# Respacing the steps of an attention head between projection granules, and hinting a loop's branch

## The diff under test

The steps of one head are placed at new granule numbers. With i counted from the head's scores, before and after:

| step | engine | before | after |
|---|---|---|---|
| scores | PE | 0 | 0 |
| mask, maxima | DVE | 0 | 1 |
| exponentials | ACT | 0 | 2 |
| factors | DVE | 2 | 3 |
| transposes | DVE | 3 to 6 | 4 to 7 |
| high and low parts of the probabilities | ACT, DVE | 7 | 8 |
| product with the values | PE | 9 | 10 |
| gating | DVE | 9 | 11 |
| high part of the result | ACT | 9 | 12 |
| low part of the result | DVE | 10 | 13 |

The heads still start ten granules apart. ACT takes the ZC chunk out of PSUM at step 99 for step 96, with a wait of its own for the last head's product with the values, whose operand lies in the same buffer (`tok_b`). The transposes of the convolution's input start at step 99 for step 97, behind a wait for the last gating. On PE, the loop over the groups is built with a hint on its back edge.

```diff
@@ -82,8 +82,9 @@
 ZA, KV, Q, H, CG, ZC, BG = range(CH)
 PAIR = (1, 0, 1, 0, 1, 0, 2)
 
-I_S, I_T, I_V, PERIOD = 57, 60, 66, 10
-I_U = CH * GC - 15
+I_S, I_M, I_E, I_P, I_T, I_V, I_O, PERIOD = 57, 58, 59, 60, 61, 67, 68, 10
+I_U = CH * GC - 13
+I_Z = I_O + PERIOD * (GQA - 1) + 1
 TQ = 32
 NQ = P // TQ
 CP = 16
@@ -630,7 +631,7 @@
                                 act.activation(v_strips(v_parts, 0, 0), v_strips(tok_b, 0, 1), ACT.Copy
                                                ).then_inc(v_h.sem, 1)
                     for r in range(GQA):
-                        if i == I_S + PERIOD * r:
+                        if i == I_E + PERIOD * r:
                             act.wait_ge(neg_v.sem, neg_v.at(g, 2 * r + 2))
                             act.activation(ec[:, :, 0:NC], sc[:, :, :], ACT.Exp, scale=SCALE)
                             for t in range(TT):
@@ -647,14 +648,15 @@
                                                ).then_inc(pt_h.sem, 1)
                             act.activation(p_hi[:, :, :, :], p_t[:, :, 0:2, :], ACT.Copy
                                            ).then_inc(pt_h.sem, 1)
-                        if i == I_V + PERIOD * r:
+                        if i == I_O + PERIOD * r + 1:
                             act.wait_ge(o_in.sem, o_in.at(g, r + 1))
                             act.activation(mix_hi[:, bass.ds(g * 4 + r, 1), :].rearrange("p a t -> p (a t)"),
                                            att[:, :], ACT.Copy).then_inc(o_hi.sem, 1)
                     if i == GC * (H + 1):
                         act.wait_ge(q_in.sem, q_in.at(g, 1))
                         evacuate(tok_a, ACT.Copy, H, g, h_tok)
-                    if i == GC * (ZC + 1):
+                    if i == I_Z:
+                        act.wait_ge(o_ps.sem, o_ps.at(g, GQA))
                         evacuate(tok_b, ACT.Silu, ZC, g, zc_tok)
                     split(PRO + i + AHEAD, g)
 
@@ -865,7 +867,7 @@
                                 low(v_strips(v_parts, 1, 0), v_strips(tok_b, 0, 1),
                                     v_strips(v_parts, 0, 0), v_l.sem)
                     for r in range(GQA):
-                        if i == I_S + PERIOD * r:
+                        if i == I_M + PERIOD * r:
                             diagonal = causal[:, :].rearrange("p (a k) -> p a k", a=1).to_broadcast([P, 2, P])
                             both = bank[4][:, 0:2 * (CP + P)].rearrange("p (b k) -> p b k", b=2)[:, :, CP:]
                             dve.wait_ge(s_ps.sem, s_ps.at(g, 2 * r + 1))
@@ -894,7 +896,7 @@
                             dve.tensor_tensor(sc[:, :, :], sc[:, :, :], c_max[:, :].rearrange(
                                 "p (t a) -> p t a", a=1).to_broadcast([P, TT, NC]), ALU.subtract
                                 ).then_inc(neg_v.sem, 1)
-                        if i == I_S + PERIOD * r + 2:
+                        if i == I_P + PERIOD * r:
                             dve.wait_ge(exp_in.sem, exp_in.at(g, r + 1))
                             dve.tensor_reduce(s_sum[:, :, 0], ec[:, :, 0:NC], AX.X, ALU.add
                                               ).then_inc(rcp_v.sem, 1)
@@ -932,12 +934,12 @@
                             low(pc_s[rows, :], pc_t[rows, :], pc_s[0:TQ, :], pt_l.sem)
                             dve.wait_ge(pt_h.sem, pt_h.at(g, 3 * r + 3))
                             low(p_lo[:, :, 0:2, :], p_t[:, :, 0:2, :], p_hi[:, :, :, :], pt_l.sem)
-                        if i == I_V + PERIOD * r:
+                        if i == I_O + PERIOD * r:
                             dve.wait_ge(o_ps.sem, o_ps.at(g, r + 1))
                             dve.wait_ge(z_in.sem, z_in.at(g, 1))
                             dve.tensor_tensor(att[:, :], bank[6][:, 0:T], z_t[:, r, :], ALU.mult
                                               ).then_inc(o_in.sem, 1)
-                        if i == I_V + PERIOD * r + 1:
+                        if i == I_O + PERIOD * r + 2:
                             dve.wait_ge(o_hi.sem, o_hi.at(g, r + 1))
                             at = bass.ds(g * 4 + r, 1)
                             low(mix_lo[:, at, :].rearrange("p a t -> p (a t)"), att[:, :],
@@ -950,6 +952,7 @@
                                               ALU.mult).then_inc(u_tok.sem, 1)
                     if i == I_U:
                         dve.wait_ge(u_tok.sem, u_tok.at(g, 2))
+                        dve.wait_ge(o_in.sem, o_in.at(g, GQA))
                     if I_U <= i < I_U + NQ:
                         last = features(z_t, blocks_of(tok_a), i - I_U)
                     if i == I_U + NQ - 1:
@@ -1254,7 +1257,7 @@
                 if i == GC * BG:
                     pe.wait_ge(exp_in.sem, exp_in.at(g, GQA))
 
-            with pe.Fori(0, NKV) as g:
+            with nc.Fori(0, NKV, engines=(pe.engine,), hint_back_edge=True) as g:
                 for c in range(CH):
                     chunk_granules(PRO + c * GC, g, TURN, xt_hi, xt_lo, PAIR[c],
                                    lambda j, c=c: group_steps(g, c * GC + j))
```

## The computation

```python
D_MODEL, SEQ = 4096, 256          # 16 heads of 128, 4 key/value groups, W_CONV = 2048
proj = einsum('btd,df->btf', x, w_in)
h, bg, cg, z_conv, q, k_cmp, v_cmp, k_slc, v_slc, k_win, v_win, z_att, gate_logits = split(proj)
y_conv = bg * conv3_causal(cg * h) * silu(z_conv)
# attention: three branches (compressed, selected, window), each a softmax(q k) v
o = g0 * o_cmp + g1 * o_slc + g2 * o_win          # g = sigmoid(gate_logits)
y_att = o * silu(z_att)
out = einsum('btf,fd->btd', concat([y_conv, y_att]), w_out)
return layer_norm(2**0.25 * x + out, ln_g, ln_b)
```

## The kernel as it stood

| | |
|---|---|
| time, median of 3 executions | 1768.74 us (1765.51 to 1769.12) |
| profiled execution, its own time | 1773.03 us |
| profiled execution, span | 1771.4 us |
| PE busy | 1742.8 us (98%) |
| DVE busy | 1210.7 us (68%) |
| ACT busy | 789.4 us (45%) |
| mean granted clock of PE | 0.994 |

### Its profile

One profiled execution on the slowest core, in us unless ns is written; L12 is line 12 of the kernel. 1 busy time (PEld: TensorE's weight loads), 2 busy tenths in 40 slices (PEclk: granted clock), 3 DMA queues, 4 the chain that ended last, 5 costly groups with the idle time before them and its releaser, 6 DMA issues.

```text
span 1771.4 us, 24149 instructions
## 1 busy us (share of the span) xinstructions
PE 1742.8 (98%) x7879; PEld 1443.0 (81%) x7879; DVE 1210.7 (68%) x1857; ACT 789.4 (45%) x958; POOL 81.2 (5%) x101
## 2 busy tenths in 40 slices
PE   8999999999999999999999999999999999999997
PEld 6888888888888888888888887888888888888885
DVE  5666657888655687876567887656787865555555
ACT  4454444444444444444445454444535343333343
POOL 2000000001000000010000001000000021111112
PEclk9999999999999999999999999999999999999998
DMA  8676766556676555667665556676555776666654
GB/s 285 175 227 181 196 194 178 177 167 189 201 194 191 177 178 167 180 196 213 196 191 162 180 169 198 196 202 188 159 180 175 257 220 218 207 204 204 207 187 149
DMA packets 236961, 341.74 MB, mean 193 GB/s; under 512 B 12060, under 2 KB 94348, under 8 KB 236716
## 3 DMA queue, kind: packets, MB, share of 16 engines
q1 hardware_dynamic: 234688, 333.49, 63.1%
q0 software_dynamic: 2160, 6.79, 1.1%
HBM read 336.04 MB, written 4.19 MB: 192 GB/s over the span
## 4 chain that ended last, share of the span: by engine, by line
PE 78%; DVE 12%; issue 5%; ACT 4%; DMA 1%; SPq 0%; DVEq 0%; POOL 0%; ACTq 0%; POOLq 0%
PE bank L1079 25%; PE bank L1081 25%; PE bank L1080 25%; DVE parts L718 4%; DVE p_t L924 4%; ACT parts L559 2%; ACT prob L638 1%; DMA raw<-in_w_in 1%; DVE prob L914 1%; DVE s_max L885 1%; PE bank L1086 0%; DVE tok_a L949 0%; ACT p_hi L648 0%; DVE ec L910 0%; DVE a_t L708 0%
## 5 line engine op out<-in xcount | busy, mean ns | idle before, releaser
L718 DVE TENSOR_TENSOR parts<-raw,parts 128x1024 fp32r<-128x1024 f32 x616 | 760.6, 1243 | 490.3 <-ACT parts L559 486.2
L559 ACT ACTIVATE parts<-raw 128x1024 fp32r<-128x1024 f32 x616 | 645.3, 1060 | 713.0 <-PE bank L1081 635.0
L1079 PE MATMUL bank<-parts,xt_hi 128*128 128x512 f32 x1920 | 753.4, 392 | 4.2 <-issue 2.2
L1081 PE MATMUL bank<-parts,xt_lo 128*128 128x512 f32 x1920 | 749.4, 390 | 0.0
L1080 PE MATMUL bank<-parts,xt_hi 128*128 128x512 f32 x1920 | 749.2, 390 | 0.0
L1079 PEld LDWEIGHTS bank<-parts,xt_hi 128*128 128x128 f32 x1920 | 361.8, 188 | 80.3 <-issue 3.5
L1081 PEld LDWEIGHTS bank<-parts,xt_lo 128*128 128x128 f32 x1920 | 361.5, 188 | 76.0
L1080 PEld LDWEIGHTS bank<-parts,xt_hi 128*128 128x128 f32 x1920 | 362.0, 189 | 73.5
L1079 PE MATMUL bank<-parts,mix_hi 128*128 128x512 f32 x512 | 199.6, 390 | 0.0
L1080 PE MATMUL bank<-parts,mix_hi 128*128 128x512 f32 x512 | 199.2, 389 | 0.0
L1081 PE MATMUL bank<-parts,mix_lo 128*128 128x512 f32 x512 | 199.2, 389 | 0.0
(11 more groups left out here) (158 smaller groups left out, 692.9 us busy)
## 6 DMA issues: line engine op xcount, KB each, us to landing
raw<-in_w_in SPq DMA_DIRECT2D x420, 512.0 KB, 3.7
raw<-in_w_out SPq DMA_DIRECT2D x128, 512.0 KB, 4.5
raw<-in_w_in SPq DMA_DIRECT2D x128, 256.0 KB, 3.1
x_tok<-in_x SPq DMA_DIRECT2D x16, 256.0 KB, 5.7
x_res<-in_x POOLq DMA_DIRECT2D x8, 512.0 KB, 4.6
out_y<-y SPq DMA_DIRECT2D x16, 256.0 KB, 2.4
raw<-in_cmp_w_k SPq DMA_DIRECT2D x4, 512.0 KB, 4.8
raw<-in_cmp_w_v SPq DMA_DIRECT2D x4, 512.0 KB, 4.4
```

What stands on the lines that cost most here:

```text
L559: act.activation(w_hi[s][:, :], raw[s][:, :], ACT.Copy).then_inc(s_hi, 1)
L718: dve.tensor_tensor(w_lo[s][:, 0:width], raw[s][:, 0:width], as_f32(w_hi[s][:, 0:width]), ALU.subtract).then_inc(s_lo, 1)
L1079: pe.matmul(acc, xh, wl, start=first and k == 0, stop=False)
L1081: mm = pe.matmul(acc, xl, wh, start=False, stop=last and k == GK - 1)
```

## Measured

The kernel now needs 0.55% less time.

The changed kernel takes 1759.34 us (median of 6, 1758.08 to 1759.97), the kernel before 1768.93 us (median of 6, 1765.51 to 1775.5). The ratio is 0.9945, with an interval of 0.9934 to 0.9956: about 9.6 us faster, forecast 6.8.

The account below looks back on a forecast made before the run. The prediction took PE, 98% busy, to bound the kernel. It summed 5.5 us from the heads and 1.3 us from the loop's returns to 6.8 us, so 1768.7 becomes 1762 us, between 1757.5 and 1767 (faster 0.80).

Parts of the forecast that it names:

- The heads cost 5.7 us: PE before the product with the values: 4.4 us idle told plus 0.16 us at each of 8 heads; 5.5 gained.
- The chain ends 1.2 us later: DVE's chain to the low part ends about 1.2 us later, while PE comes 1.7 us later to the product.
- the third head's wait: PE's delay of 1.06 us before the third head's product, 0.90 us told as idle; should go by a narrow margin.
- The split of 1.23 us that was to hold up the mask: On DVE, the mask now stands behind one more split of 1.23 us, which takes back some of the 2.73 gained.
- The return of the group loop costs 2.7 us: PE's "issue" at three loop returns, 2.2 us plus 0.16 each; half counted, 1.3 us, as no row shows a hint's effect.
- The matmuls stay the same, and nothing behind the loop moves: PE's matmuls and the code behind the group loop are unaffected, so PE keeps the gain.
- The other side: DVE work stacks up: splits about 0.5 us late at 16 heads, third head's wait stays; about 1773 us, slower 0.05.
- both terms of the sum: The gains expected on PE: 5.5 us at the heads and 1.3 us at the loop's returns, together 6.8 us.

## Review

### Why the prediction was right, and what it sized wrong

The main cause of the 9.6 us (1768.93 to 1759.34 us) is that PE comes to the product with the values one granule (2.73 us) later, when DVE's chain (maxima, factors, four steps of transposes, low part) is done: about 7 of the 9.3 us by which the stretch from the first scores of the heads to the last got shorter. The rest is the hint. PE sets the time: it was busy for 98% of the span, and while it waits for that chain nothing makes the time up later. Before, it did so at 8 of 16 heads. With the hint alone the kernel took 1766.3 us; with the hint and only the product and what follows it moved 1759.73 us, as with the whole change. With all the steps moved but the product the kernel took 1777.75 us, and PE waited at all 16 heads.

- *The heads cost 5.7 us, of which 5.5 come back.* Right in kind, short in size. The new spacing without the hint took 1760.77 us against 1769.13, and 7.3 us less from the first to the last scores. The starts of PE before give 5.7 us ahead of the product and 0.8 us more behind it: at the 8 heads that waited the matmul after the product's first starts 0.23 us later for 0.12. The sum had only the gap itself.
- *The chain ends 1.2 us later behind the scores, so the third head's wait goes by a narrow margin.* The wait went; the estimate of 1.2 us was high. From the third head's scores to the low part it took 26.6 us before (352.07 to 378.71) and 27.3 after (347.46 to 374.78), 0.7 us more, and 1.12 us of room were left. The split of 1.23 us that was to hold up the mask did not: the mask starts 1.6 us behind the scores in both kernels (353.68 and 349.02). The 0.7 us arise between the end of the maxima and the factors, 5.13 us before and 5.85 after: DVE waited for ACT there for 2.85 us at once, and waits for 1.40 and 1.75 us after, so the split that stands between now runs in time that was idle before. At the first head of a pass, which had room, the chain ends 2.3 us later (24.7 to 27.1 us behind the scores) and still 1.3 us before the product.
- *The return of the group loop costs 2.7 us, of which half comes back.* For its size this is the term that was mis-sized most: all of it came back. The hint alone took the kernel from 1769.13 to 1766.3 us, and 2.5 us off the stretch between the scores (the stops less a late split of the weights). No stop is told as "issue" at any return in the four kernels with the hint, 2.2 us in the kernel before and 1.9 us in the spacing without the hint. The Trainium skill, "Runtime: NRT & Kernel Launch", section "Instruction fetch mechanics", says that a taken branch to a target outside the engine's window of instructions forces a fetch before work goes on. The places of the stops agree, at the loop's returns alone, and so does a count: the profile's instruction queue `q8` has 65 packets (1.06 MB) in the two kernels without the hint and 63 (1.03 MB) in the four with it. That a fetch is what a stop waits for is not shown.
- *The matmuls stay the same, and nothing behind the loop moves.* Nearly. From the last scores to the end it takes 435.9 us before and 436.1 after. But once in the loop, some 20 us after the first return, a granule comes 0.6 us late (0.44 us of idle time told), because a split of the weights on DVE is late. The sum of what the trace shows is 5.7 + 0.8 + 2.7 + 0.3 - 0.7 = 8.8 us (0.3 for the matmul behind each return, 0.7 for the late granule and the matmul behind it) of the 9.3 measured. The half us that is left fits the order of PE's matmuls: the product now stands right before the next head's scores, where a granule lay between. At the first head of each pass, where PE waited in neither kernel, it is 29.70 us from its scores to the second head's before and 29.57 after, 0.5 us over four passes. No run takes this apart from the wait.
- *The other side, splits piling up late on DVE at each head for about 1773 us.* It did not come: no head shows PE waiting for a split.

The time lay inside the range although both terms of the sum were too small, the heads by about 1.5 us and the return of the loop by 1.2 us or more; the range was wide enough for both, and what was left out on the other side was small (the late split, 0.7 us).

The moves of the ZC chunk's evacuation and of the convolution's steps were not tried apart. They follow from the later product, as they need its result or its buffer, and PE waits for neither before or after.

### What to carry to other kernels

When a bound engine meets a chain of other engines at a fixed place in its program, put the meeting one unit of its work later before you reorder the chain: here one granule was worth 6.6 us with the chain at its old steps (1766.3 to 1759.73) and 18.4 us with the chain at its later ones (1777.75 to 1759.34), and with the granule there the reordering was worth nothing (1759.73 to 1759.34). Read the delay from the distance between starts, not from the idle time told, and count the slower restart behind it (0.1 us a stop here). Where a long loop's return shows "issue" on the bound engine, try a hint on its branch: here all of the stops went, 2.7 us, and 2.5 us were kept.

### What the runs showed of the hardware that I had not expected

The returns of DVE and ACT, which have no hint, leave them idle for longer than PE's stops: DVE for 2.4 to 3.0 us and ACT for 2.6 to 3.8 us, in all six kernels. The timeline of DVE after, at the first return (the last bracket is the idle time before and what ended it):

```profile
446.26 1.23 DVE L720 TENSOR_TENSOR parts<-raw,parts 128x1024 fp32r<-128x1024 f32 x1 [1.49 <-ACT parts L560]
449.87 1.29 DVE L799 TENSOR_TENSOR tok_b<-bank,tok_b 128x512 f32<-128x512 f32 x2 [2.38 <-issue]
...
468.77 1.22 DVE L720 TENSOR_TENSOR parts<-raw,parts 128x1024 fp32r<-128x1024 f32 x1 [1.76 <-ACT parts L560]
```

The timeline of ACT at the same return, and of PE where a split of the weights is late:

```profile
450.07 1.28 ACT L560 ACT_TABLE_LOAD   x1 [3.84 <-issue]
```

```profile
470.05 0.50 PE L1082 MATMUL bank<-parts,xt_hi 128*128 128x512 f32 x1 [0.44 <-DVE parts L720]
```

I had taken DVE's return for the cause, hidden before by PE's own stop of 0.9 us. The other kernels speak against it. With the product alone moved, and the hint, PE did not stop at the return either and DVE was idle for longer, 2.85 us, yet no split was late. What goes with the late split is ACT's idle time: 3.84 us after the change and 3.72 us with the hint alone, the two executions with a late split, and 2.6 to 3.2 us at the other sixteen returns of the six executions, which had none. ACT makes the high part that DVE's split waits for. Why ACT stood longer at those two is open.

The granted clock fell at the end of the prologue in five of the six profiled executions. It was 0.72 over 128 to 140 us in the execution before, where PE had sat idle for 2.9 us for `hid` and its matmuls then started 0.43 us apart for 0.23 (1.2 GHz for 2.4); it was 0.86 in those of the four experiments (2.3 to 3.3 us idle), and 1.00 after the change (1.7 us idle). The idle time alone does not order them: 3.3 us went with 0.86 and 2.9 us with 0.72. The prologue's code is the same in all, so this is counted as no part of the gain; a comparison of the two spans alone would have told 13.1 us for 9.6.
